# Seven pairs of gate tiles by one level of Strassen's scheme

## The edit

Seven pairs of gate tiles (tiles 31 to 44) are no longer multiplied as two tiles. The 2048 x 256 weights of a pair and the 2048 x 576 tokens are each taken as 2 x 2 quarters, and one level of Strassen's scheme (in the form with shared sums) gives the four results from seven quarter products of 1024 x 128 weights with 288 tokens, 24 matmuls each, in place of eight. The sums of the token quarters are made once, by VectorE and GpSimd, during the pairs before. Of each pair, GpSimd makes two and VectorE two of the four sums of weight quarters. The pair has one scale for both tiles, ScalarE makes the seven high parts, VectorE the seven low parts (GpSimd did so before), and VectorE sums the products from PSUM into the gate buffer, where ScalarE takes the tanh of the pair. The weights are loaded in halves of a tile into six buffers. The margin of the scale goes from 2 to 4. Not shown are the buffers' places, the changed counts of semaphores, and the loads around it.

```diff
+
+
+PAIR0 = 5
+NP = GT1 // 2 - PAIR0
+N_S0 = N_GT + 2 * PAIR0
+A12, A11, S4, S3, S1, S2, A22 = range(7)
+
...
+def slot_at(m):
+    return (m + 2 + min(m // 7, 3)) % 4
+
...
+            def load_half(q, place):
+
+                if q == 0:
+                    sp.wait_ge(hi_ready, N_S0 - 1 + place // 2)
+                elif place < 2:
+                    sp.wait_ge(lo_ready, N_S0)
+                    if q >= 2:
+                        sp.wait_ge(part_lo, 7 * (q - 2) + (6, 7)[place])
+                else:
+                    sp.wait_ge(part_lo, 7 * (q - 1) + (3, 5)[place - 2])
+                if q:
+                    sp.wait_ge(half_here[place], loads_of(q - 1))
+                c0 = CUT["gt"] + (2 * (PAIR0 + q) + place // 2) * P
+                sp.dma_start(half_of(HALVES[q][place]).rearrange("p (k c) -> p k c", k=8),
+                             w_cols(c0, k0=(8, 0, 0, 8)[place], kn=8).rearrange("(k p) c -> p k c", p=P)
+                             ).then_inc(half_here[place], 16)
+
...
+            def third_sum(k):
+                a = t_acc3[:, :]
+                h, l = t16[:, 2, k, 0, :], t16[:, 2, k, 1, :]
+
+                def q(kh, half, hl):
+                    return x16[:, 8 * kh + k, hl, META + half * OUTH:META + (half + 1) * OUTH]
+                link(nc.gpsimd.tensor_tensor(a, q(1, 1, 0), q(0, 1, 0), ALU.subtract))
+                link(nc.gpsimd.tensor_tensor(a, a, q(1, 1, 1), ALU.add))
+                link(nc.gpsimd.tensor_tensor(a, a, q(0, 1, 1), ALU.subtract))
+                link(nc.gpsimd.tensor_copy(h, a))
+                link(nc.gpsimd.tensor_tensor(l, a, h, ALU.subtract))
+
+            for n in range(N_GT, N_S0):
                 split_scaled(n, 0.5)
+                if N_S0 - 10 <= n < N_S0 - 2:
+                    third_sum(n - N_S0 + 10)
+
+            def pair_sums_and_scale(q):
+                a12, a11, a21, a22 = HALVES[q]
+                pool.wait_ge(half_here[1], loads_of(q))
+                pool.wait_ge(half_here[2], loads_of(q))
+                if q == 0:
+                    pool.wait_ge(sums_dve, 4)
+                else:
+                    pool.wait_ge(part_lo, 7 * (q - 1) + S3 + 1)
+                nc.gpsimd.tensor_tensor(sum_buf[:, :], half_of(a11), half_of(a21), ALU.subtract).then_inc(sums_pool, 1)
+                pool.wait_ge(sums_pool, 2 * q + 1)
+                pool.wait_ge(squares_step, pair_squares_at(q, 2))
+                pool.wait_ge(half_here[3], loads_of(q))
+                nc.gpsimd.tensor_tensor(half_of(a21), half_of(a21), half_of(a22), ALU.add).then_inc(sums_pool, 1)
+                scale, back = pair_col(w_scale, q), pair_col(w_back, q)
+                pool.wait_ge(norm_here, N_S0 + 2 * q - N_IQ + 2)
+                nc.gpsimd.tensor_scalar(w_half, pair_col(w_norm, q).bitcast(I32), 2.0 ** -24, None, ALU.mult
+                                        ).then_inc(scale_step, 2)
+                pool.wait_ge(scale_step, pair_scale_at(q, HALF_AT))
+                nc.gpsimd.tensor_scalar(scale.bitcast(I32), w_half, -EXP_ONE, (204 - MARGIN) * EXP_ONE, ALU.mult, ALU.add
+                                        ).then_inc(scale_step, 2)
+                pool.wait_ge(tile_taken, N_S0 + 2 * q - C_OF + 1)
+                nc.gpsimd.tensor_scalar(back.bitcast(I32), w_half, EXP_ONE, (50 + MARGIN) * EXP_ONE, ALU.mult, ALU.add
+                                        ).then_inc(scale_step, 2)
+                pool.wait_ge(scale_step, pair_scale_at(q, INVERSE_AT))
+                nc.gpsimd.tensor_scalar(back, back, 0.5, x_back, ALU.mult, ALU.mult).then_inc(scale_step, 2)
+                pool.sem_inc(lo_ready, 2)
+
+            for q in range(NP):
+                pair_sums_and_scale(q)
+            pool.wait_ge(part_lo, 7 * NP)
+            split_scaled(N_ZA, 0.5)
 
...
+            def pair_square(q, place):
+                act.wait_ge(half_here[place], loads_of(q))
+                if place == 2:
+                    act.wait_ge(squares_step, pair_squares_at(q, 1))
+                out = squares[:, place % 2 * SPLIT:(place % 2 + 1) * SPLIT]
+                ins = nc.scalar.activation(out, half_of(HALVES[q][place]), ACT.Square,
+                                           accum_out=pair_sums[:, place:place + 1])
+                if place:
+                    ins.then_inc(squares_step, 1)
+                if place == 3:
+                    act.wait_ge(squares_step, pair_squares_at(q, 3))
+                    nc.scalar.activation(pair_sums16[:, :], pair_sums[:, :], ACT.Copy).then_inc(squares_step, 1)
+
+            def take_pair_norm(q):
+                if q:
+                    act.wait_ge(parts_used, 7 * (q - 1) + S1 + 1)
+                else:
+                    act.wait_ge(pair_norm_out, 1)
+                nc.scalar.activation(pair_col(w_norm, q), pair_norm_col(q), ACT.Copy).then_inc(norm_here, 2)
+
+            def part_high(q, idx):
+                m = 7 * q + idx
+                act.wait_ge(scale_step, pair_scale_at(q, SCALE_AT))
+                if slot_before(m):
+                    act.wait_ge(parts_used, slot_before(m))
+                else:
+                    act.wait_ge(block_used, N_S0 - 1 if slot_at(m) >= 2 else N_S0)
+                if idx in (S3, S1):
+                    act.wait_ge(sums_pool, 2 * q + (1 if idx == S3 else 2))
+                if idx in (S2, S4):
+                    act.wait_ge(sums_dve, 2 * q + (5 if idx == S2 else 6))
+                nc.scalar.activation(part_slot(whi16, m), part_source(q, idx), ACT.Copy, scale=pair_col(w_scale, q)
+                                     ).then_inc(part_hi, 1)
+
+            def turn_gates(i):
+                act.wait_ge(quads, 6 * i + 6)
+                act.wait_ge(scale_step, pair_scale_at(i, BACK_AT))
+                nc.scalar.activation(tmp_gate[:, :, :], tmp_gate[:, :, :], ACT.Tanh, scale=pair_col(w_back, i)
+                                     ).then_inc(tile_taken, 2)
+                act.wait_ge(tile_taken, N_S0 + 2 * i + 1 - C_OF + 3)
...
+                before_pair(s)
+                if i:
+                    turn_gates(i - 1)
+                if q < NP:
+                    pair_square(q, 0)
+                    pair_square(q, 1)
+                part_high(i, S1)
+                if q < NP:
+                    pair_square(q, 2)
+                part_high(i, S2)
+                exps(s)
+                biases(s)
+                part_high(i, A22)
+                act.sem_inc(hi_ready, 2)
+                act.sem_inc(half_hi, 2)
+                if q < NP:
+                    pair_square(q, 3)
+                    take_pair_norm(q)
+                    part_high(q, A12)
+                    part_high(q, A11)
+                    part_high(q, S4)
+                else:
+                    square(N_ZA)
+                    act.wait_ge(parts_used, 7 * i + S1 + 1)
+                    take_norm(N_ZA)
+                    act.wait_ge(part_lo, 7 * i)
+                    scaled_hi(N_ZA)
+                    square(N_ZA + 1)
+                    turn_gates(i)
             before_pair(PAIRS)
+            act.wait_ge(pair_norm_out, 2)
+            take_norm(N_ZA + 1)
             next_hi(N_ZA)
 
             for t in gate_stored:
...
+            def sums_of_x(c):
+
+                a = t_acc[:, :, :]
+
+                def q(kh, half, hl):
+                    return quarter(kh, half, hl, 2 * c, 2)
+
+                def halves_of(j):
+                    hi, lo = t16[:, j, 2 * c:2 * c + 2, 0, :], t16[:, j, 2 * c:2 * c + 2, 1, :]
+                    link(nc.vector.tensor_copy(hi, a))
+                    return link(nc.vector.tensor_tensor(lo, a, hi, ALU.subtract))
+
+                link(nc.vector.tensor_tensor(a, q(0, 1, 0), q(0, 0, 0), ALU.subtract))
+                link(nc.vector.tensor_tensor(a, a, q(0, 1, 1), ALU.add))
+                link(nc.vector.tensor_tensor(a, a, q(0, 0, 1), ALU.subtract))
+                halves_of(0)
+                link(nc.vector.tensor_tensor(a, q(1, 1, 0), a, ALU.subtract))
+                link(nc.vector.tensor_tensor(a, a, q(1, 1, 1), ALU.add))
+                halves_of(1)
+                link(nc.vector.tensor_tensor(a, q(1, 0, 0), a, ALU.subtract))
+                link(nc.vector.tensor_tensor(a, a, q(1, 0, 1), ALU.add))
+                halves_of(3)
+                dve.sem_inc(sums_dve, 1)
+
+            def part_low(q, idx):
+                m = 7 * q + idx
+                dve.wait_ge(part_hi, m + 1)
+                nc.vector.scalar_tensor_tensor(part_slot(wlo16, m), part_source(q, idx), pair_col(w_scale, q),
+                                               part_slot(whi16, m), ALU.mult, ALU.subtract).then_inc(part_lo, 1)
+
+            def weight_sums(q):
+                a12, a11, a21, _ = [half_of(x) for x in HALVES[q]]
+                dve.wait_ge(sums_pool, 2 * q + 2)
+                dve.wait_ge(part_lo, 7 * q + 2)
+                nc.vector.tensor_tensor(a11, a21, a11, ALU.subtract).then_inc(sums_dve, 1)
 ```

(181 more changed lines are left out.)

121 lines of the change are left out of this document (102 added, 19 removed).

## What the kernel has to compute

```python
def in_project(x, w_in, ln_idx_g, ln_idx_b):
    ...
    q, k, v, iq, ik, iw, za, cu, zc, gt = jnp.split(x @ w_in, cuts, axis=-1)
...
def merge_and_norm(x, attn, za, c, zc, gt, ...):
    a_br = (attn * jax.nn.silu(za)) @ w_att_out
    c_br = (jax.nn.silu(layer_norm(c, ln_conv_g, ln_conv_b)) * jax.nn.silu(zc)) @ w_conv_out
    gate = jax.nn.sigmoid(gt.astype(jnp.float32)).astype(x.dtype)
    mixed = gate[..., 0, :] * a_br + gate[..., 1, :] * c_br
    return layer_norm(DEEPNORM_ALPHA * x + mixed @ w_o, ln_post_g, ln_post_b)
```

## The kernel as it stood

| | |
|---|---|
| time, median of 3 runs | 1503.97 us (1503.6 to 1504.08) |
| profiled execution | 1504.5 us, its span 1502.7 us |
| TensorE busy (matmul) | 1489.3 us, 99% of the span |
| ScalarE, VectorE, GpSimd busy | 887.8, 678.3, 668.7 us |
| chain that ended last | TensorE 97%, of which line 1837 (projection tiles) 61% |
| granted TensorE clock | 0.998 of full speed |

### One profiled run, no edit

One profiled execution on the slowest core, in us unless ns is written; L12 is line 12 of the kernel. 1 busy time (PEld: TensorE's weight loads), 2 busy tenths in 40 slices (PEclk: granted clock), 3 DMA queues, 4 the chain that ended last, 5 costly groups with the idle time before them and its releaser, 6 DMA issues.

```text
span 1502.7 us, 28644 instructions
## 1 busy us (share of the span) xinstructions
PE 1489.3 (99%) x11036; PEld 1165.8 (78%) x11036; DVE 678.3 (45%) x1444; ACT 887.8 (59%) x1218; POOL 668.7 (44%) x665
## 2 busy tenths in 40 slices
PE   9999999999999999999999999999999999999997
PEld 9955677887777777777777777877777777888885
DVE  4244677762341010118888888594232222121028
ACT  5798756666665565665566666778876665221120
POOL 5344434433332443365555555775444444333350
PEclk9999999999999999999999999999999999999999
DMA  7334342333334555633333333334454444722213
GB/s 269 85 85 120 89 121 78 86 104 91 89 107 116 157 145 141 198 93 99 90 85 85 85 85 85 103 80 121 120 154 126 148 120 147 287 87 84 84 56 126
DMA packets 246595, 174.11 MB, mean 116 GB/s; under 512 B 10449, under 2 KB 222897, under 8 KB 245631
## 3 DMA queue, kind: packets, MB, share of 16 engines
q1 hardware_dynamic: 241319, 162.00, 37.3%
q10 hardware_dynamic: 5160, 10.48, 1.9%
HBM read 156.31 MB, written 16.87 MB: 115 GB/s over the span
## 4 chain that ended last, share of the span: by engine, by line
PE 97%; ACT 2%; DVE 0%; issue 0%; DVEq 0%; POOL 0%; ACTq 0%
PE ps L1837 61%; PE ps L2211 13%; PE ps L1808 12%; PE ps L1909 3%; PE ps L1975 1%; PE ps L2104 1%; PE ps L1805 1%; PE ps L1804 1%; PE ps L2094 1%; ACT x L1016 1%; PE ps L2063 1%; ACT whi L961 0%; ACT squares L943 0%; ACT scaled L960 0%; PE ps L2002 0%; PE ps L2012 0%
## 5 line engine op out<-in xcount | busy, mean ns | idle before, releaser
L1837 PE MATMUL ps<-x,whi 128*128 128x288 f16 (+2 forms) x4864 | 925.4, 290 | 0.0
L1837 PE MATMUL ps<-x,wlo 128*128 128x288 f16 (+2 forms) x2432 | 706.4, 290 | 0.0
L1837 PEld LDWEIGHTS ps<-x,whi 128*128 128x128 f16 x4864 | 471.5, 98 | 148.2 <-issue 8.4
L826 POOL TENSOR_TENSOR wlo<-scaled,whi 128x1024 f16<-128x1024 f32 x192 | 410.5, 2160 | 313.1 <-ACT whi L961 313.1
L1837 PEld LDWEIGHTS ps<-x,wlo 128*128 128x128 f16 x2432 | 237.9, 98 | 71.2
L960 ACT ACTIVATE scaled<-raw,few 128x1024 f32<-128x1024 f32 x192 | 219.5, 1143 | 16.4 <-ACT tmp_gate L1110 7.2
L961 ACT ACTIVATE whi<-raw,few 128x1024 f16<-128x1024 f32 x192 | 218.5, 1138 | 0.0
L950 ACT ACTIVATE few<-ps 128x1 f32<-128x1 f32 x96 | 16.3, 170 | 340.4 <-PE ps L1848 328.2
L2211 PE MATMUL ps<-b,whi 128*128 128x288 f16 x1024 | 188.5, 286 | 0.0
L943 ACT ACTIVATE squares<-raw 128x2048 bf16<-128x2048 f32 x95 | 180.3, 1898 | 0.0
L1635 DVE SCALAR_TENSOR_TENSOR ps<-U,dwT,ps 128x512 f32<-128x512 f32 x232 | 175.2, 755 | 0.0
(11 more groups left out here) (308 smaller groups left out, 1483.0 us busy)
## 6 DMA issues: line engine op xcount, KB each, us to landing
raw<-in_w_in_dram SPq DMA_DIRECT2D x82, 1024.0 KB, 5.7
raw<-in_w_o_dram SPq DMA_DIRECT2D x16, 1024.0 KB, 5.0
both_gates<-gates_dram SPq DMA_DIRECT2D x16, 576.0 KB, 6.8
raw<-in_w_att_out_dram SPq DMA_DIRECT2D x16, 512.0 KB, 4.1
raw<-in_w_conv_out_dram SPq DMA_DIRECT2D x16, 512.0 KB, 5.4
gates_dram<-tmp_gate ACTq DMA_DIRECT2D x24, 288.0 KB, 2.1
vpage<-in_cache_v_dram SPq DMA_DIRECT2D x32, 128.0 KB, 2.8
kTs<-in_cache_k_dram SPq DMA_DIRECT2D x64, 64.0 KB, 1.8
```

Source lines behind the costliest of these rows:

```text
L826: ins = nc.gpsimd.tensor_tensor(wlo16[:, buf, c], scaled[:, c], whi16[:, buf, c], ALU.subtract)
L1837: ins = mm(ps[:, bank + half, 0:width], w[b][:, k, :], x16[:, k, x, t0 + half * width:t0 + (half + 1) * width], start=(k == 0 and m == 0), ...
```

## Expected

TensorE, busy 99% of the span, was taken to bound the kernel. 1504 - 20.6 saved + 19 at borders + 8 for entry, exit and later loads gave 1510 us; the prediction was 1509 us, range 1494 to 1522 us.

## Timing with the edit

The edit cost 3.0% of the run time.

The changed kernel takes 1549.13 us (median of 4 runs, 1548.26 to 1549.9); the kernel before took 1504.03 us beside it. The ratio is 1.030, 95% interval 1.0282 to 1.0317: 45 us slower, where 1509 us, 1494 to 1522, was predicted. One figure further up is misread: in the trace of the kernel before, the seven pairs begin at 425 us of the span, not near 458.

A forecast was written before the change was run, and what follows sets the result against it.

The forecast's parts named there:

- The entry: Ahead of the first pair: VectorE's last quarter of token sums, 10 us, precedes the first A12; 5 us estimated uncovered.
- The saving: On TensorE's path: each of seven pairs loses one quarter product of 24 matmuls, 2.94 us, 20.6 us in all.
- The border between pairs: At six borders TensorE waits for VectorE's last sum, 9.7 us after S1: about 3.8 us each, 19 us net of attention.
- Later loads and exit: At the exit from the pairs and in the later loads: 3 us added.
- The way to the other side: VectorE gets the next pair's parts done earlier, about 1 us left per border, near 1492 us; faster by over 0.2%: chance 0.27.

## Review

### Why the prediction had the direction right and the size wrong

**Main cause.** In the seven pairs TensorE used to find everything ready: 0.55 us idle between 400 and 690 us. After the change it stands for 47.1 us there and loses 13.4 us more to half clock (1.2 in place of 2.4 GHz behind its waits), against 20.6 us of matmuls saved: 47.1 - 0.55 + 13.4 - 20.6 = 39.3 us of the 43.7 us by which the span grew. What it stands for is a chain of hand-overs through the queues of ScalarE, VectorE and GpSimd, each of which works in the order of the program. A large link is the making of the low fp16 parts of the weights (low halves) on VectorE, seven a pair, 1.2 to 1.3 us each in most cases. With the low halves left out, and nothing else changed, the changed kernel took 1532.9 us (1549.1 with them). With the low halves kept, but three pieces of work moved earlier in their queues (VectorE's last sums of a pair, the last token sums, the fourth square) and the weight loads moved to ScalarE's queue, it took 1530.2 us. With both it took 1504.7 us. Singly they win 16 and 19 us, together 44: each hides behind the other, which fits with how little one wait taken away alone did. Whether the low halves are the costliest link is not shown, since no run left another one out.

**The steps that failed.** The prediction let the added work cost 27 us: 19 at the borders between pairs, 5 at the entry into the first pair, 3 for all later loads and the exit. The borders came out as it said. The entry, the later squares and the exit, set at 8 us, held TensorE for 26.4 us, and the half clock, which the sum left at nothing, cost 13.4 us.

**The saving: right.** Eight quarter products became seven, 2.94 us for each of seven pairs. With the work and the loads moved and the low halves left out, the fourth pair still took only 1.8 us less than before (22.9 against 24.7): TensorE waited twice in it for its own last product, 0.30 and 0.46 us, and each wait hides by the estimate below some 0.17 us more. The prediction counted the full 2.94.

**The border between pairs: right.** The first product of a pair takes the PSUM bank of the old pair's fifth product, and so waits for VectorE's last sum. The prediction put 9.7 us from the end of the fifth product to that sum and, net of attention, 19 us of idle time at six borders. Measured: 9.5 us at the border read, and 17.4 us, from 0.6 to 4.6 us at a border. The durations taken from other lines held: 1.24 us for a low half at this border (1.28 taken), 1.22 for a weight sum, 0.45 for a sum of products. The Trainium skill, "VectorE: DVE Perf Modes", section "The perf-mode tier table", says that an fp32 tensor_tensor runs in the plain mode only, 2293 ns for 2048 columns; half of that as an estimate for 1024, 1.15 us, is near the 1.22 us measured here.

**The entry: too small, and for another reason.** The prediction let 5 us of the last token sums show ahead of the first product. Measured: 8.9 us there and 2.0 us behind the second product. The token sums were not what showed: TensorE stopped at 427.28 us and the last token sum ended at 428.15. The other 8 us are a chain behind them that the prediction left out. GpSimd's first weight sum shares its memory with the accumulator of the token sums and waits for them, and the scale of the first pair stands behind GpSimd's two sums in its queue, though its norm had been taken at 419.9 us; then come the first high and low half. In the timeline of the kernel after, the two sums and the first product:

```profile
428.38 2.34 POOL L977 TENSOR_TENSOR sum_buf<-raw 128x1024 f32<-128x1024 f32 x1 [23.38 <-DVEq L1751]
430.79 2.34 POOL L981 TENSOR_TENSOR raw<-raw 128x1024 f32<-128x1024 f32 x1
436.22 0.66 PE L2570 MATMUL ps<-x,whi 128*128 128x288 f16 x2 [8.94 <-DVE wlo L1756]
```

**Later loads and exit: too small.** 3 us were set down. Measured: 9.5 us for the next pair's squares and 6.4 us at the exit (3.6 + 1.45 for squares, 0.8 and 0.55 for ScalarE and VectorE), of which the last 0.55 us stood there before the change as well. The worst single wait, 6.7 us, has ScalarE take the exponentials of attention ahead of the square that TensorE was waiting for. Moving that square forward alone gave 1547.4 us: its 9.5 us went, but the borders grew by 3.8 us, the loss to half clock by 4.4 us, and smaller waits came.

**The clock: not in the sum at all.** 13.4 us. The prediction priced a wait by its length. The kernel before, with seven waits of 5.4 to 6.0 us put in and its matmuls untouched, took 54.6 us more: 39.8 us of waits, and 14.3 us lost because the work behind them ran at 1.2 in place of 2.4 GHz for a while. The Trainium skill, "TensorE: Matmul & The Clock Gate", section "HAM oscillation — how this bites in real kernels", tells of the same where each group of matmuls waits for a DMA: the clock falls in the wait, so that every group starts cold. The trace agrees with it, at half clock behind each of the seven waits.

**The sum, corrected.** -20.6 saved, +17.4 borders, +11.0 entry, +9.5 squares of the next pair, +5.9 exit, +2.1 own products, +13.4 half clock = +38.7 us; gaps too short for a line of their own, 0.7 us, bring it to the 39.3 us above within rounding. The rest of the 43.7 us in the spans, 4.4 us, is by estimate the last matmul before each of some twenty waits, which the trace shows as busy for 0.29 us where one matmul in a row takes 0.12 (11.78 us for 96), and 0.8 us idle ahead of 400 us. The way to the other side that the prediction named, VectorE being done early, did not come about: even without any low halves the kernel is only level with the kernel before.

### What to carry to other kernels

Where the busiest engine never waits, fewer instructions on it are worth their time only if everything that feeds it still has slack. Write down for each buffer and each small result (here a scale) the chain from the last use to the next, through every in-order queue, and compare it with the shortened period. Price a wait of TensorE at its length plus what the half clock behind it costs: here 54 us for 40 us of waits of 5.4 to 6.0 us. When taking away one wait changes nothing, take away several at once before calling it harmless: two sets of changes that won 16 and 19 us singly won 44 us together.

### What the runs showed of the hardware that was not expected

- Half clock can follow waits that are far shorter than a pair, but not every wait brought it. In the kernel after, behind the 4.6 us at the border ahead of 537.42 us, the granted clock was 0.50 up to about 542 us, and TensorE did 10 instructions in 2 us; behind the 2.5 us at the border ahead of 475.81 us it stayed at 1.00:

```profile
536.00:538.00 2.00, 0.58 (x3) 0.50 0.68 177
538.00:540.00 2.00, 2.00 (x10) 0.50 1.17 323
540.00:542.00 2.00, 2.00 (x10) 0.50 1.19 297
542.00:544.00 2.00, 2.00 (x16) 0.84 0.87 312
```

```profile
474.00:476.00 2.00, 0.19 (x2) 1.00 0.00 0
476.00:478.00 2.00, 2.00 (x18) 1.00 0.04 12
```

- Less idle time didn't mean less time at half clock in proportion: with three pieces of work moved earlier in their queues, 31.7 us idle lost 12.2 us, against 13.4 us for 47.1 us.
- With those three pieces moved, sixteen loads of 64 KB pages took 17.3 us to issue from SyncE's queue, 1.1 us each, and held back the weight loads behind them. Moving the latter to another queue brought the time from 1532.1 to 1530.2 us, no more than the spread of the runs, with as much idle time as before (31.9 us).
- In the kernel after, six of the 49 low halves took 2.2 to 3.3 us and not 1.3, each while GpSimd made a weight sum, as here:

```profile
513.35 2.36 POOL L977 TENSOR_TENSOR sum_buf<-raw 128x1024 f32<-128x1024 f32 x1 [2.64 <-DMA raw<-in_w_in_dram]
514.07 2.72 DVE L1756 SCALAR_TENSOR_TENSOR wlo<-scaled,few,whi 128x1024 f16<-128x1024 f32 x1 [4.29 <-ACT whi L1370]
```
